# Delta rule stage of a hybrid encoder step: the transposed inverse is turned on TensorE and kept by ScalarE, and seven in place of four gate blocks are computed in the stage's head

### What does this kernel compute?

```python
def delta_chunk(state, inputs):
    q, k, v, g, beta = inputs
    ...
    gc = jnp.cumsum(g, axis=-1)
    decay = jnp.exp(jnp.where(tri, gc[..., :, None] - gc[..., None, :], -jnp.inf))
    k_beta = k * beta[..., None]
    lower = jnp.where(strict, jnp.einsum('bhid,bhjd->bhij', k_beta, k) * decay, 0.0)
    a = jnp.eye(c, dtype=q.dtype) + lower
    rhs = jnp.concatenate([v * beta[..., None], k_beta * jnp.exp(gc)[..., None]], axis=-1)
    sol = lax.linalg.triangular_solve(a, rhs, left_side=True, lower=True, unit_diagonal=True)
    ...
# in layer:
    (qa, ka, va, qi, ki, wi, qb, kb, vb, zb, bb, ab, gate_a, gate_b) = split_columns(h @ w['w_in'])
    merged = jax.nn.sigmoid(gate_a) * ya + jax.nn.sigmoid(gate_b) * yb
```

### Which lines change?

1. `x_level` no longer multiplies Z by X: it transposes (turns) Y through the identity into the same half of the PSUM bank. `keep_x` goes from DVE to ACT: a plain copy from PSUM into X in place of an addition.
2. `LEFT` is 7 in place of 4: three own blocks (16 to 18 of `NOB`) are computed in the delta block's head and no longer in the projection block. ACT's `split` there returns for a block beyond the list.
3. On SP the three loads for the added blocks stand behind `to_blocks(1)`.
4. ACT's work within a step is written in another order, with the four copies of X in it.

```diff
-LEFT = 4
+LEFT = 7
...
             def split(n):
+                if n >= len(order):
+                    return
                 weights.wait(act, Q_BLOCKS + n)
...
+            to_blocks(1)
+            for b in range(early.slots - LEFT, 0):
+                ready.wait_low(sp, b - early.slots)
+                early.load(sp, b)
             for m in range(NT):
-                if m == 0:
-                    to_blocks(1)
                 store_inverted(m)
...
             def x_level(n, at, p):
                 pe.wait_ge(y_kept[p], joined[n] + at + 1)
                 for h in range(H2):
-                    mm = nc.tensor.matmul(p_yx[p][:, H2 + h, :], Z[:, H2 * p + h, :], X[:, n % 2, H2 * p + h, :], start=True,
-                                          stop=True)
+                    mm = nc.tensor.transpose(p_yx[p][:, H2 + h, :], Y[:, n % 2, H2 * p + h, :], ident)
                 mm.then_inc(x_done[p], 1)
...
-            def keep_x(n, at, p):
-                dve.wait_ge(x_done[p], squared[n] + at + 1)
...
-                mine = X[:, n % 2, pair[p]]
-                nc.vector.tensor_tensor(mine, mine, p_yx[p][:, H2:2 * H2], ALU.add).then_inc(x_kept[p], 1)
...
+            def keep_x(n, at, p):
+                act.wait_ge(x_done[p], squared[n] + at + 1)
+                nc.scalar.copy(X[:, n % 2, pair[p]], p_yx[p][:, H2:2 * H2]).then_inc(x_kept[p], 1)
...
+            def step(n):
+                m = front_of(n, 0)[0]
+                keep_x(n, 0, 0)
+                if m:
+                    row_exp(m)
+                    exps(m)
+                keep_x(n, 0, 1)
+                if m:
+                    scale_v(m)
+                    keep_q(m)
+                if n:
+                    keep_values(n - 1)
+                split_in(n, [0])
+                keep_x(n, 1, 0)
+                keep_x(n, 1, 1)
...
+                if m:
+                    send_lower(m)
+                split_in(n, [1, 2])
```

More of the change, by code:

```diff
@@ L2832, in keep_y @@
                 nc.vector.tensor_tensor(mine, mine, p_yx[p][:, 0:H2], ALU.add).then_inc(y_kept[p], 1)
-            def keep_x(n, at, p):
-                dve.wait_ge(x_done[p], squared[n] + at + 1)
-                if at:
-                    dve.wait_ge(x_kept[p], squared[n] + at)
-                else:
-                    dve.wait_ge(x_spread, n + 1)
-                mine = X[:, n % 2, pair[p]]
-                nc.vector.tensor_tensor(mine, mine, p_yx[p][:, H2:2 * H2], ALU.add).then_inc(x_kept[p], 1)
             def next_state(n):
@@ L2878, in step @@
                         gaps(m)
-                    if at < last:
-                        keep_x(n, at, 0)
                     if n and third == 0:
@@ L3018, in split, with split_in @@
                 nc.scalar.copy(ready.w_hi[:, b % ready.slots], early.raw[:, b % early.slots]).then_inc(ready.w_high, 1)
[L3020 to L3037 removed]
+            def keep_x(n, at, p):
+                act.wait_ge(x_done[p], squared[n] + at + 1)
+                nc.scalar.copy(X[:, n % 2, pair[p]], p_yx[p][:, H2:2 * H2]).then_inc(x_kept[p], 1)
+            def split_in(n, thirds):
+                for third in thirds:
+                    b = len(levels_of(n)) * (n - 1) + third
                     if 0 <= b < ready.slots:
                         split(b)
+            def step(n):
[13 more added lines that the diff above has]
+                keep_x(n, 1, 1)
+                if n == NTP - 1:
+                    act.wait_ge(own_keys, 1)
+                    act.wait_ge(cleared, 1)
+                    nc.scalar.copy(VT[:, :, 0:SEQ_S], front_0[:, :, 0:SEQ_S]).then_inc(own_kept, 1)
+                if m:
+                    send_lower(m)
+                split_in(n, [1, 2])
             for m in range(AHEAD):
```

20 lines of the change are left out of this document (removed).

### What did one profiled run look like?

The page is one execution under the profiler, slowest core; times in us unless marked ns, Lnnn a source line. Parts: engine busy times, 40 slices in busy tenths (PEclk is TensorE's granted clock), DMA queues, the critical chain, the costliest instruction groups (busy, mean ns, idle before and its releaser), DMA issues. The chain is left out here.

```text
span 1410.9 us, 24929 instructions; the slowest of 8 cores (1404.1 to 1410.9 us)
## 1 busy us (share of the span) xinstructions
PE 1304.2 (92%) x9047; PEld 1209.7 (86%) x9047; DVE 1047.5 (74%) x1933; ACT 591.0 (42%) x1204; POOL 412.0 (29%) x542
## 2 busy tenths in 40 slices
PE   3899999999999999999999979998796998889996
PEld 3799999999999999999988849998576888789996
DVE  5787777777777777777758357899634777689976
ACT  6622233333333222333345255676653323366654
POOL 5711111112221111111112004667206676213320
PEclk8999999999999999999999999999998999999998
DMA  5111111112111111111111043221205211267863
GB/s 167 61 46 46 53 46 50 54 49 67 46 46 45 46 46 53 46 49 53 51 38 51 13 147 125 90 91 61 68 2 164 60 48 48 79 215 252 270 220 122
DMA packets 61851, 115.72 MB, mean 82 GB/s; under 512 B 20105, under 2 KB 26249, under 8 KB 61474
## 3 DMA queue, kind: packets, MB, share of 16 engines
q1 hardware_dynamic: 60002, 109.99, 24.5%
q10 hardware_dynamic: 1584, 2.95, 0.7%
q0 software_dynamic: 144, 1.18, 0.2%
HBM read 108.63 MB, written 5.46 MB: 81 GB/s over the span
## 5 line engine op out<-in xcount | busy, mean ns | idle before, releaser
L1185 PE MATMUL ffn_bank<-ffn_planes_b,ffn_wc 128*128 128x264 f32 x1848 | 252.8, 286 | 2.4 <-POOL ffn_planes_b L857 2.4
L1185 PEld LDWEIGHTS ffn_bank<-ffn_planes_b,ffn_wc 128*128 128x128 f32 x1848 | 237.7, 190 | 2.6 <-issue 2.6
L231 PE MATMUL ffn_bank<-o_d,o_a 128*128 128x512 f32 x960 | 225.3, 393 | 2.2 <-DVE o_d L956 2.2
L231 PEld LDWEIGHTS ffn_bank<-o_d,o_a 128*128 128x128 f32 x960 | 178.8, 188 | 42.5 <-DVE o_d L956 2.4
L847 POOL TENSOR_TENSOR ffn_s<-ffn_quarter 128x512 f32<-128x512 f32 x22 | 29.4, 1336 | 547.9 <-DMA ffn_quarter<-in_ffn_up 542.8
L1185 PE MATMUL ffn_bank<-ffn_planes_a,ffn_wc 128*128 128x256 f32 x1320 | 176.0, 283 | 0.0
L1002 DVE SCALAR_TENSOR_TENSOR o_x<-ffn_bank,o_x 128x512 f32<-128x512 f32 x280 | 172.4, 678 | 0.0
L1185 PEld LDWEIGHTS ffn_bank<-ffn_planes_a,ffn_wc 128*128 128x128 f32 x1320 | 166.6, 191 | 0.1
L951 DVE TENSOR_TENSOR ffn_wc<-ffn_quarter,ffn_wc 128x512 fp32r<-128x512 f32 x129 | 101.7, 789 | 78.2 <-ACT ffn_wc L665 78.1
L688 ACT COPY ffn_part<-ffn_bank 128x256 f32<-128x256 f32 (+1 forms) x132 | 49.5, 375 | 263.4 <-PE ffn_bank L1185 260.4
L665 ACT CAST ffn_wc<-ffn_quarter 128x512 fp32r<-128x512 f32 x132 | 81.9, 621 | 51.8 <-PE ffn_bank L1185 51.6
(11 more groups left out here) (464 smaller groups left out, 2802.9 us busy)
## 6 DMA issues: line engine op xcount, KB each, us to landing
ea_raw<-in_w_last SPq DMA_DIRECT2D x60, 512.0 KB, 4.8
qk_w_mix<-in_w_mix SPq DMA_DIRECT2D x33, 512.0 KB, 3.9
ffn_quarter<-in_ffn_up SPq DMA_DIRECT2D x44, 256.0 KB, 2.7
ffn_quarter<-in_ffn_gate SPq DMA_DIRECT2D x44, 256.0 KB, 3.2
xT<-in_ffn_down SPq DMA_DIRECT2D x22, 512.0 KB, 3.9
mf_raw_d<-in_ffn_down SPq DMA_DIRECT2D x44, 256.0 KB, 5.3
o_x<-in_x SPq DMA_DIRECT2D x7, 512.0 KB, 11.7
lower_d<-dl_low ACTq DMA_DIRECT2D x9, 256.0 KB, 2.0
```

The costliest lines, as they stand in the source:

```text
L231: mm = nc.tensor.matmul(out, stationary(k)[a], moving(k)[b], start=(start and at == 0 and i == 0), stop=(stop and 3 * at + i == n - 1))
L1185: mm = nc.tensor.matmul(out, wc[:, ring(n, c), low, k], b[:, k], start=(fresh and k == 0 and i == 0), stop=(k == KD // 2 - 1 and i == 2), ...
```

### What were the times without the change?

| what | value |
|---|---|
| median of 3 runs | 1419.25 us (1414.42 to 1419.99) |
| the profiled execution | 1412.78 us |
| its span, slowest core (core 1) | 1410.9 us |
| spans of all cores | 1404.1 to 1410.9 us |
| busy shares in the span | PE 92%, DVE 74%, ACT 42%, POOL 29% |
| mean granted TensorE clock, core 1 | 0.967 |

### What was predicted before the run?

Bounds: ACT's closing chain in the projection block, solve 0 in the delta block's head, steps beside the chain of solves. -4.9 + 2.6 - 2.9 = -5.2 us from 1419.25 gives 1414.0 us; range -8.5 to -2, 1410.8 to 1417.3.

### Faster or slower?

New time over old: 0.997, so close to no change.

The changed kernel takes 1411.5 us (median of 13 runs, 1409.8 at least), the kernel before, timed beside it, 1416.1: a ratio of 0.997 with a 95% interval of 0.9957 to 0.9984, that is 2.3 to 6.1 us less. A second timing gave 0.9954 (0.9914 to 0.9994). The profiled execution takes 1411.4 us around a span of 1409.4; before it was 1412.8 around 1410.9. So it became faster, by less than 0.5%, as forecast; the forecast difference was -5.2 and the one measured is -4.3. For the profiled execution 1407.6 was forecast; it took 1411.4. And the sum hides terms that went another way.

The account below looks back on a forecast made before the run.

Parts of the forecast that it names:

- The closing chain of the projection block: End of projection block: three casts leave ACT's closing chain, so product 1 starts earlier; -4.9 us, bounds 4.2 to 5.3.
- Low parts beside solve 0: Delta block's head: three added DVE low parts hold up POOL's solve 0 by 0.87 each; +2.6 us, bounds 0 to 3.7.
- the failed step: Delta block's head: seven gate blocks end 6 us later than four did, inside PE's free 8 us; wait before expansion 0 some 4.
- rival B: Steps give nothing (late X or POOL's work), or a late load ends the seventh block 3 us behind expansion 0; 1417.0, chance 0.18.
- Turning: Delta block's steps: X by turning shortens plain steps to 13.2, gain limited by the solves, mostly at solve 6; -2.9, bounds 0 and 5.
- rival C: Steps: turns replace products, PE waits more and its clock falls, 1.7 us per stretch, one in each of eight steps; 1424.4, chance 0.09.
- I am wrong if the clock row of a step is below 1.00: Sign against the forecast in the delta block's steps: PE's clock falling below 1.00 in any step.
- ACT's new order: Steps: X's second copy loses some 0.1; in steps 4 and 5 a copy ahead of the scaled values costs 0.4, about all their gain.

Follow-up runs that it names:

- the added subtractions: Changed kernel with three more unused 128x1024 SBUF-to-SBUF subtractions on DVE behind the joins of gate blocks 1 to 3; mean span -1.9 us, ratio 0.9997 to the kernel before.
- turning alone: Changed kernel with LEFT back at 4, so X by turning and ACT's new order only; mean span -2.5 us against the kernel before, ratio 0.9996.
- blocks alone: Kernel before with LEFT = 7 and SP's loads in the change's order, X still by products; mean span -2.1 us against the kernel before, ratio 0.9971.

### Where the prediction was right and where it missed

**The closing chain of the projection block, -4.9.** Right in place and size: 4.9 in the mean, POOL's additions unchanged at 8.30. What the prediction didn't know is that a good part of it depends on the low parts having gone from DVE: with only the casts out of the way it is 3.1, and 1.1 of that are lost before the delta block.

**Low parts beside solve 0, +2.6.** Right in mechanism: 0.93 each by the added subtractions, against the 0.87 forecast. Solve 0 grew by 2.2 in the mean, as some low parts now fall before it or into solve 1. The Trainium skill (SBUF — State Buffer, section "SBUF: two separate sides") has the pair of ports as an exclusive lock for the whole length of such an operation; the rows agree with the lock, and POOL's 0.22 becomes 1.10 beside an added subtraction of 1.23, so POOL loses 0.88 of it and not all.

**What the head costs beside it: the failed step.** The prediction let the seven gate blocks end 6 us later than the four did, with 2 us of PE free, and expansion 0 wait some 4 us. Counted from the start of the delta block, PE ends them 9.1 us later in the mean, and 1.4 us before expansion 0. The sum took 2.0 us of PE for each block and took the blocks as ready once their loads were issued. On core 3 the three added loads were issued from 1068.3 to 1070.4, in time, and landed some 7 us behind their issue. On half of the cores the seventh block ends 1.6 to 2.7 us later than the transfer of solve 0 would have allowed. What was not reckoned with: while five of the seven loads run the DMA engines are full (shares of 0.87 and 1.01), a cast waits 4.63 us, and PE, having waited, does the rest partly at 1.2 GHz. I had this as the late load in rival B, with its bound at 3 us. It adds 1.1 to expansion 0 in the mean, and on some cores low parts that slip behind solve 0 lengthen solve 1 (11.55 from end to end against 11.12). From the end of solve 0 to expansion 8 the changed kernel is 1.4 behind turning alone, blocks alone 1.9 behind the kernel before. In time the whole head costs 2.8, which is what is left of 4.9 and no measurement of its own, and by the stages 3.6; how much of it is solve 0 and how much the late block is therefore not settled closer than that.

**Step 0 at the full clock: not forecast.** PE comes to it from work and it takes 12.8 in place of 15.2 us where it does, on cores 0, 1, 3, 4 and 7. Four of these are the cores with the late seventh block, so that the late block is paid back by the fast step: from the end of solve 0 to expansion 1 these four take 18.9 us in the mean, and 19.2 was the mean before. On cores 2, 5 and 6 expansion 0 still waited 1.5 to 2.4 us for its transfer, and step 0 has 0.80 to 0.88 and takes 14.4 to 15.3. Most of the gain is lost again to the solves: the same gain without anything else gave 0.9 of 2.2 at expansion 8.

**Turning, -2.9.** Measured alone -2.5, by stages and in time. As forecast the end gains less than the steps could give: steps 1 and 3 take 13.44 in place of 14.43 us where no solve holds them and the clock is 1.00 (with turning alone on most cores), where 13.2 was forecast, and expansions 4 and 7 come to wait for transfers. The gain sits at solve 6, which starts 6.1 behind the end of solve 5 with turning alone and 6.3 in the changed kernel, in place of 8.8, in the mean. The term was read off core 1, where the interval was 7.1, nearly the shortest of the eight (6.8 to 10.7).

**The clock, rival C.** I had the fall of the clock in each step, and at 0.09. Steps 2 to 5 show 1.00 on all cores, before and after. Steps 1, 6 and 7, which had 1.00 on all cores before, do not. In step 1 cores 2, 5 and 6 have 0.89 and lose 1.6 each against cores 0, 4 and 7, that is 0.6 in the mean, more than in step 7; nothing was tried against it. It falls too in step 7 (0.77 to 0.88 over the step on five cores, four of which wait 1.2 to 2.0 us for the transfer at expansion 7), which costs 0.45 in the mean, and in step 6 on cores 5 and 6 (0.87), where PE waits for no transfer. Cores 2 and 4 wait 1.1 and 1.3 at expansion 7 and keep 1.00. A fall costs up to 1.6 in step 1 and 1.5 in step 7, near the 1.7 that rival C had; in step 6 it costs little, as those steps take 13.5 and 13.6 beside 13.2 to 14.1. It comes in some steps and not in all. The sentence "I am wrong if the clock row of a step is below 1.00" came true in all three. The Trainium skill (TensorE: Matmul & The Clock Gate, section "Part 4: PE-mode transpose") says that a transpose doesn't count as busy in the way a matmul does; step 3 of the changed kernel, with more turned blocks than before, has 1.00 with 12.60 of 14.30 us busy (row below), so it did not decide there, and in step 7 products in the gap of the wait kept the clock. What took it in steps 1 and 6 was not tried. Over the profiles of all kernels here, steps 1 and 7 have 1.00 on all 32 cores with X by products, and step 6 on 30 of them; with X by turning, the clock fell in step 1 on 15 of 80 cores and in step 6 on 20. So it goes with the turning. But PE also works less there than before (in step 6 10.63 us of 13.2 to 14.1 at the full clock, against 11.10 of 13.4), and no run parts the two: the rule may bear, and it isn't shown.

```profile
1127.80:1142.10 14.30, 12.60 (x105) 1.00 0.14 31
```

**ACT's new order.** In the plain steps of cores 1, 3 and 6 no wait of PE for ACT is seen. In steps 4 and 5 the scaled values, which now stand behind a copy of X, hold up the turning of the queries; PE's wait in step 4 of core 1:

```profile
1148.33 0.63 PE L2548 MATMUL dl_front<-ident,dl_qhat 128*128 128x128 f32 x4 [1.15 <-ACT dl_vb L2960]
```

It is as long in step 5; before, the two waits together were 0.7. So the order costs 0.8 in each of these steps where 0.4 was forecast, and they take 16.6 and 16.95 us in place of 16.5 and 16.85: all that turning gives there is gone, where the prediction had "about all". Attention kept its 48.3 us.

In all: forecast were -4.9, +2.6 and -2.9, that is -5.2; the experiments have -4.9, +2.8 and -2.5, that is -4.6, and the change as a whole -4.5 and -4.3. As the 2.8 is a remainder, this shows that the halves add up, and not that each price is right. That +2.6 stands beside +2.8 is partly luck: the late seventh block and the fast step 0, neither of them forecast, nearly cancel. The range of -8.5 to -2 is narrower than the bounds of its terms, which add up to -10.3 and -0.5; it fits only if not all of them are met at once, and the prediction doesn't say so.

### What carries over to other kernels?

Work moved into a free stretch of one engine brings its loads and its operations on other engines: reckon the DMA engines of that stretch and each SBUF to SBUF operation of DVE beside GpSimd as well as the free time. In a loop beside which a serial chain runs, a faster step is worth what the chain was waiting for it, and no more; look for the iteration at which the chain waits. And where a faster step creates a wait on PE, look for what the clock does behind it.

### What was not expected of the hardware?

- A subtraction of 128x1024 on DVE takes 3.07 to 3.09 us in place of 1.23 beside POOL's additions of 128x1040, and beside small POOL operations 1.23: the large ones hold up DVE, the small ones are held up by it.
- A wait of 2 us on PE for a transfer was followed by 8 us with the clock 0.58 in the mean; with eight products of 128x128, some 1.8 us, in the gap it was 1.00 on all cores.
- With X by turning the clock fell in step 1 on three of eight cores (0.89, 15.08 us in place of 13.44), with no wait at the expansions around it.
- With five of the gate blocks' loads under way the 16 DMA engines had shares of 1.01 and 0.87 at 266 and 337 GB/s, and a load of 512 KB came 4.63 us after its cast could have started.
